# The last expert of a hybrid encoder layer: GpSimd multiplies seven output tiles by the final norm's weight, VectorE scales them

## The chip, the cores and the metric

The kernel runs on one core of one Trainium2 chip. The metric is the device time of one execution in microseconds, from its start to its end on the chip. A profile is one further execution with the hardware profiler on; its own time is given beside the times of the runs. The core's engines are TensorE (PE, matrix products; PEld its weight load), VectorE (DVE), ScalarE (ACT), GpSimd (POOL) and SyncE (SP, which here only issues DMAs). Each runs its own list of instructions; they meet at semaphores alone.

## What is computed

A layer over 1536 tokens of width 1024 (1024 of a prompt, 512 of a sample): attention of two kinds, an output projection added to the input, a mixture of 16 experts in which each expert picks its tokens, and a final norm. What matters here is the end:

```
def rmsnorm(x, g, eps=RMS_EPS):
    y = xf * lax.rsqrt(jnp.mean(xf * xf, axis=-1, keepdims=True) + eps)
    return (y * g.astype(jnp.float32)).astype(x.dtype)

# expert e, with its 128 + 64 tokens idx and their gates
h = silu(xg @ w_gate) * (xg @ w_up)
y = (h @ w_down) * gate
out = zeros.at[idx].add(y)

x = x + expert_choice_moe(rmsnorm(x, norm2), ...)
return rmsnorm(x, final_norm)
```

All is float32. The kernel keeps that precision by splitting a factor in two parts, a rounded one and the rest, and adding the products of the parts.

## The kernel before, in words

The kernel has stages: projections, attention, output projection with router, experts. The change is in the last, the function `experts`, and there in the last of 16 experts (`x.is_last`). Each engine has its own program in it (`@block.tensor`, `.vector`, `.scalar`, `.gpsimd`, `.sync`), and the order in each is written out by hand.

One expert on each engine. TensorE makes gate and up products for eight blocks f of the hidden width (L2148, L2150), then in `output_half(x, 0)` and `output_half(x, 1)` the two halves of the output's columns (L2167 to L2171). Weights come in 12 units; a unit u is rounded by ScalarE (`split_rounded`, L1980) and the rest formed by VectorE (`split_rest`, L1781), two instructions each, both of 128x1024. Units 8 and 9 serve the first output half, 10 and 11 the second. VectorE and ScalarE go through 16 steps z: in steps 1 to 8 they take the products of block z-1 (`move` L1985 and L1986, `sums` L1787 and L1790), form the hidden values (`silu` L2003, `hidden` L1796, `round_hidden` L2007, `hidden_rest` L1803), and between them they split units. The first matmul of `output_half(x, 0)` waits until `hidden_rest(5)` is done, the seventh and eighth block of it for `hidden_rest(6)` and `(7)`; each of the four quarters waits for its unit.

An expert's rows are normally scattered with an add into `x2` in HBM. The last expert does it another way. When expert 14's rows are in (about 1700 us), SyncE loads `x2` as twelve tiles of 128 rows (`load_final`, L1665); tiles 0 to 2 go to `own_rows`, 3 to 11 to the buffers of the raw weights as they come free. For each tile t ScalarE sums the squares (`final_square`, L2012), adds epsilon for three tiles at once (`add_final_eps`, L2018), GpSimd takes the power -0.5 of the three (`final_roots`, L1740), VectorE multiplies the tile by root and weight in one instruction in place (`final_scale`, L1848), and SyncE stores it to `y` in the order of t (L1680). The weight is scaled once, in step 6 (L1951). Tiles are scaled in steps 8 (0 to 2), 11 (3 to 5), 14 (6 to 8) and after the steps (9 to 11).

The rows of the last expert itself are wrong in these tiles, and are done anew: GpSimd gathers their `x2` rows (L1753, in `finish`), VectorE adds the expert's output to them for columns 0 to 511 and 512 to 1023 (`finish_rows(x, 0)` and `(x, 1)`, L1859, L1861, L1865), ScalarE sums their squares (`row_square`, L2040, with `scale_output`, L1993, for the rows that come from another block), GpSimd takes the root (`row_roots`, L1746), VectorE scales them (`finish_scale`, L1870), and GpSimd scatters them over `y` (L1762), after all twelve tiles are stored.

Of the kernel before, what the change touches and what calls it, by code (L numbers as in the profile page):

```python
# [25 lines left out]
ALU = mybir.AluOpType  # L26
# [3 lines left out]
P = 128  # L30
D = 1024
# [3 lines left out]
TILES = N // P  # L35
# [30 lines left out]
RMS_EPS, SUBLN_EPS = 1e-6, 1e-5  # L66
# [3 lines left out]
class Program:  # L70
# [10 lines left out]
    def sem(self, name, stack):  # L81
        return stack.enter_context(self.nc.semaphore(name))
# [59 lines left out]
def projections(p):  # L142
# [18 lines left out]
    with ExitStack() as st:  # L161
# [37 lines left out]
        norm1_loaded = sem("norm1_loaded")  # L199
        x_loaded = [sem(f"x_loaded{k}") for k in range(TPC)]  # L200
        slab_loaded = [sem(f"slab_loaded{i}") for i in range(2)]
        ident_zeroed = sem("ident_zeroed")
        ident_ready = sem("ident_ready")
        squared = sem("squared")
        eps_added = sem("eps_added")
        rstd_ready = sem("rstd_ready")
# [51 lines left out]
        with nc.Block() as block:  # L258
# [63 lines left out]

            @block.gpsimd
            def _(pool):
                pool.memset(p.minus_half[:, :], -0.5).then_inc(ident_zeroed, 1)
                pool.memset(p.d_eps[:, :], D * RMS_EPS).then_inc(ident_zeroed, 1)
                pool.memset(p.ident[:, :], 0.0).then_inc(ident_zeroed, 1)
                pool.memset(p.o_eps[:, :], P * SUBLN_EPS).then_inc(ident_zeroed, 1)
                pool.wait_ge(ident_zeroed, 4)
                pool.affine_select(out=p.ident[:, :], in_=p.ident[:, :], compare_op=ALU.not_equal, fill=1.0,  # L330
                                   base=0, pattern=[[-1, P]], channel_multiplier=1).then_inc(ident_ready, 1)

                def rstd(c, k):
                    t = TPC * c + k
                    pool.wait_ge(squared, t + 1)
                    ge(pool, xn_ready, t - TPC + 1)
                    pool.tensor_tensor(small[:, k:k + 1], small[:, k:k + 1], p.d_eps[:, :], ALU.add
                                       ).then_inc(eps_added, 1)
                    pool.wait_ge(eps_added, t + 1)
                    pool.tensor_tensor(small[:, TPC + k:TPC + k + 1], small[:, k:k + 1], p.minus_half[:, :],  # L340
                                       ALU.pow).then_inc(rstd_ready, 1)

                for k in range(TPC):
                    rstd(0, k)

                def spread_bias(h):
                    if h < DA_HEADS:
                        dst = d["da_rows"][h].rearrange("(p c) -> p c", c=DA_ROW)
                        src = d["bias_rows"][h, 0:DA_ROW]
                    else:  # L350
                        dst = d["wa_rows"][h - DA_HEADS].rearrange("(p c) -> p c", c=WA_ROW)
                        src = d["bias_rows"][h, DA_ROW:BIAS_COLS]
                    pool.dma_start(dst, src.partition_broadcast(P)).then_inc(bias_spread, 16)

                def body(c, more):
                    for row in range(Q_ROWS):
                        if row == Q_ROWS // 2 and more:
                            for k in range(TPC):
                                rstd(c + 1, k)
                        if row == Q_ROWS // 2 and c == 0:  # L360
                            pool.wait_ge(bias_kept, BIAS_COLS // 512)
                            pool.dma_start(d["bias_rows"], bias_rows).then_inc(bias_rows_stored, 16)
                        s = row // 2 + 2 if row < 4 else row // 2 + 4
                        g, j = groups(s)[row % 2]
                        pool.wait_ge(bank_free[bank_of(c, g)], bank_use(c, g) + 2)
                        for m in range(2):
                            for part in range(2):
                                at = (2 * m + part) * P
                                dst = q_v[row, bass.ds(TPC * c, TPC), :, at:at + P].rearrange("b d q -> d b q")
                                src = q_stage[HD * m:HD * (m + 1), j, part, :].rearrange("p (b q) -> p b q", q=P)  # L370
                                pool.dma_start(dst, src).then_inc(q_stored[j], 16)  # L371
                        h = Q_ROWS * (c - 1) + row
                        if 0 <= h < BIAS_HEADS:
                            if h == 0:
                                pool.wait_ge(bias_rows_stored, 16)
                            spread_bias(h)
                over_chunks(pool, body)
                for j in range(2):
                    pool.wait_ge(q_stored[j], 64 * Q_ROWS // 2 * CHUNKS)
# [204 lines left out]
            @block.tensor  # L584
            def _(pe):
                pe.sem_inc(projected, CREDIT)
                pe.wait_ge(ident_ready, 1)

                def make_bias(n):
                    if n == 0:  # L590
# [862 lines left out]
def experts(p):  # L1453
# [32 lines left out]
    OWN_ROWS = 3  # L1486
    FINAL_GROUP = 3
    EARLY_SQUARES = {5: (0,), 6: (1,), 7: (2,)}
    SQUARES_IN_STEP = {8: (3, 4, 5), 11: (6, 7, 8), 14: (9, 10, 11)}
    FINAL_IN_STEP = {8: (0, 1, 2), 11: (3, 4, 5), 14: (6, 7, 8)}  # L1490
    FINAL_AFTER = (9, 10, 11)
    with ExitStack() as st:
        raw = p.sb("raw_weights", [P, RAW, KT, 2 * UNIT], stack=st)
        parts = p.sb("weight_parts", [P, PARTS, 2, KT, UNIT], F32R, stack=st)
# [61 lines left out]
        final_loaded = [sem(f"final_loaded{n}") for n in range(4)]  # L1556
        final_squared = sem("final_squared")
        final_eps_added = sem("final_eps_added")
        final_rstd = sem("final_rstd")
        final_normed = sem("final_normed")  # L1560
        final_stored = sem("final_stored")
# [81 lines left out]
        with nc.Block() as block:  # L1643
# [40 lines left out]
            def _(pool):  # L1684
# [49 lines left out]
                                       base=1 - length, pattern=[[1, P]], channel_multiplier=1).then_inc(flip_ready, 1)  # L1734
                fetch_first()

                def final_roots(group):
                    ts = slice(FINAL_GROUP * group, FINAL_GROUP * (group + 1))
                    pool.wait_ge(final_eps_added, group + 1)
                    pool.tensor_tensor(final_stats[:, 1, ts], final_stats[:, 0, ts],  # L1740
                                       p.minus_half[:, :].broadcast_to([P, FINAL_GROUP]), ALU.pow
                                       ).then_inc(final_rstd, 1)
# [6 lines left out]
                def finish():  # L1749
                    for g in range(2):  # L1750
                        pool.wait_ge(scattered[g], 16 * (EXPERTS - 1))
                    for g, (rows, n) in enumerate(((base_p, CAP_P), (base_s, CAP_S))):
                        pool.indirect_dma_start(rows, None, d["x2"],  # L1753
                                                bass.IndirectOffsetOnAxis(index[0:n, 1, g:g + 1], 0)
                                                ).then_inc(base_gathered, 16)
                    for group in range(TILES // FINAL_GROUP):
                        final_roots(group)
                    row_roots()
                    pool.wait_ge(final_stored, 16 * TILES)
                    for g, (y, n) in enumerate(((y_p, CAP_P), (y_s, CAP_S))):  # L1760
                        pool.wait_ge(row_normed, g + 1)
                        pool.indirect_dma_start(d["y"], bass.IndirectOffsetOnAxis(index[0:n, 1, g:g + 1], 0),  # L1762
                                                y[:, :], None).then_inc(rows_stored, 16)
                    pool.wait_ge(rows_stored, 32)
# [10 lines left out]
            def _(dve):  # L1775
# [69 lines left out]

                def final_scale(t):
                    dve.wait_ge(final_rstd, t // FINAL_GROUP + 1)
                    dve.scalar_tensor_tensor(final_rows(t), final_rows(t), final_stats[:, 1, t:t + 1], final_weight[:, :],  # L1848
                                             ALU.mult, ALU.mult).then_inc(final_normed, 1)

                def finish_rows(x, c):

# [71 lines left out]
                def step(x):  # L1924
                    for z in range(16):
# [23 lines left out]
                        if z == 6 and x.is_last:  # L1949
# [2 lines left out]
                                              ).then_inc(final_weight_scaled, 1)  # L1952
                            dve.wait_ge(final_weight_scaled, 1)
                        if x.is_last:
                            for t in FINAL_IN_STEP.get(z, ()):
                                final_scale(t)
                    if x.is_last:
                        for c in range(2):
                            finish_rows(x, c)
                        for t in FINAL_AFTER:  # L1960
                            final_scale(t)
                        for g in range(2):
                            finish_scale(g)
# [4 lines left out]
            def _(act):  # L1968
# [85 lines left out]
                def step(x):  # L2054
                    for z in range(16):
# [23 lines left out]
                        if x.is_last:  # L2079
                            for t in SQUARES_IN_STEP.get(z, ()):  # L2080
                                final_square(t)
                                if t % FINAL_GROUP == FINAL_GROUP - 1:
                                    add_final_eps(t // FINAL_GROUP)
                    if x.is_last:
                        for g in range(2):
                            row_square(g, 0)
                        scale_output(x, 1)
                        add_row_eps()
                        for g in range(2):
                            row_square(g, 1)  # L2090
                            sum_row_squares(g)
# [205 lines left out]
```

## Time and profile before

| | us |
|---|---|
| device time, median of 3 runs (lowest, highest) | 1767.46 (1764.76, 1769.88) |
| profiled execution, its own time | 1767.66 |
| span of that profile, first to last instruction | 1765.8 |
| TensorE matmul busy, share of the span | 1717.8, 97% |
| VectorE busy | 1192.7, 68% |
| ScalarE busy | 1074.2, 61% |
| GpSimd busy | 391.2, 22% |
| mean granted TensorE clock | 0.988 of full speed |

The rows further down are quoted from the page of the profile and from views of the trace. In a row of a timeline stand the start in us from the span's start, the duration in us (of all instructions that the row merges), the engine, the line of the kernel, the operation, what is written and read with shapes, and how many there are; in brackets the engine's idle time just before it and what ended that. `x` beside a name that was cut is the tensor `x2`. Spans on GpSimd are rough.

### The profile page before, as it was taken

The numbers are of one execution on the slowest core, as the hardware profiler recorded it, in microseconds if no ns is written. First come the engines' busy times: TensorE is split into PE (matmuls) and PEld (weight loads), VectorE is DVE, ScalarE is ACT, GpSimd is POOL, SyncE is SP. The second block draws the span as 40 slices with busy tenths as digits, with TensorE's granted clock in tenths as the row PEclk, the third lists the DMA queues.
The fourth block names the chain that finished last, engine by engine and source line by source line (L and its number), as shares of the span: only waits on it lengthen the run. The fifth ranks groups of instructions, "written<-read, shape, count | busy, mean of one in ns | idle before, by whom it ended". The sixth has DMA issues, their size and how long they took to land.

```text
span 1765.8 us, 30625 instructions
## 1 busy us (share of the span) xinstructions
PE 1717.8 (97%) x10812; PEld 1554.8 (88%) x10812; DVE 1192.7 (68%) x2367; ACT 1074.2 (61%) x2140; POOL 391.2 (22%) x552
## 2 busy tenths in 40 slices
PE   9999999899999989998999999999999999999994
PEld 9789898788888878887999999999999999999994
DVE  4442533488888972147777877787777877778776
ACT  4333333389999983332566756667666666666665
POOL 1322402255555542220110011100110011100112
PEclk9999999899999999998999999999999999999998
DMA  7556645665545742334786787867868678676885
GB/s 237 129 164 196 193 127 152 161 168 156 150 150 145 217 114 107 114 114 166 266 269 247 256 263 237 273 237 256 273 227 274 240 263 279 220 265 251 268 274 220
DMA packets 203488, 367.18 MB, mean 208 GB/s; under 512 B 39055, under 2 KB 64655, under 8 KB 202831
## 3 DMA queue, kind: packets, MB, share of 16 engines
q1 hardware_dynamic: 190268, 320.92, 54.3%
q0 software_dynamic: 13120, 44.96, 9.9%
q8 instruction: 59, 0.97, 0.2%
q14 instruction: 41, 0.34, 0.1%
HBM read 321.67 MB, written 50.45 MB: 211 GB/s over the span
## 4 chain that ended last, share of the span: by engine, by line
PE 48%; DVE 2%; DMA 2%; ACT 1%; POOL 1%; issue 0%; DVEq 0%; SPq 0%; ACTq 0%; POOLq 0%
PE psum L2148 21%; PE psum L2150 10%; PE psum L2167 3%; PE psum L2168 3%; PE psum L2169 3%; PE psum L2170 3%; PE psum L2171 3%; PE psum L2133 1%; DMA own_rows<-x 1%; DMA x<-y_s,index 0%; DVE raw_weights L1848 0%; DMA rows_s<-xn,tokens 0%; DVE weight_parts L1781 0%; ACT xT_e L2012 0%; POOL final_stats L1740 0%
## 5 line engine op out<-in xcount | busy, mean ns | idle before, releaser
L2148 PE MATMUL psum<-x_parts,weight_parts 128*128 128x384 f32 x2048 | 583.6, 359 | 0.0
L2150 PE MATMUL psum<-x_parts,weight_parts 128*128 128x192 f32 x2048 | 512.7, 250 | 0.0
L1781 DVE TENSOR_TENSOR weight_parts<-raw_weights,weight_parts 128x1024 fp32r<-128x1024 f32 x384 | 451.4, 1220 | 69.3 <-ACT weight_parts L1980 69.3
L1980 ACT ACTIVATE weight_parts<-raw_weights 128x1024 fp32r<-128x1024 f32 x384 | 381.8, 1055 | 23.5 <-DMA raw_weights<-in_w_gate 11.0
L2150 PEld LDWEIGHTS psum<-x_parts,weight_parts 128*128 128x128 f32 x2048 | 391.2, 191 | 0.6
L2148 PEld LDWEIGHTS psum<-x_parts,weight_parts 128*128 128x128 f32 x2048 | 384.4, 188 | 0.8
L603 PE MATMUL psum<-x_hi,w_parts 128*128 128x512 f32 x624 | 193.6, 390 | 0.0
L1721 POOL DMA_INDIRECT x<-y_p,index x15 | 24.1, 1609 | 640.4 <-DVE y_s L1843 640.4
L2007 ACT ACTIVATE h_parts<-up_sum 128x192 fp32r<-128x192 f32 x128 | 46.7, 365 | 169.8 <-DVE up_sum L1796 169.6
L1212 PE MATMUL psum<-w_o_parts,mixed_parts 128*128 128x512 f32 x576 | 140.8, 397 | 1.2 <-DVE w_o_parts L1349 1.2
L603 PEld LDWEIGHTS psum<-x_hi,w_parts 128*128 128x128 f32 x624 | 117.1, 188 | 26.9 <-issue 2.6
L842 POOL TENSOR_TENSOR logits_da<-logits_da 128x512 f32<-128x512 f32 (+1 forms) x96 | 103.7, 1102 | 147.8 <-DVE logits_da L928 147.8
L1212 PEld LDWEIGHTS psum<-w_o_parts,mixed_parts 128*128 128x128 f32 x576 | 105.6, 188 | 23.3 <-DVE w_o_parts L1349 1.1
L603 PE MATMUL psum<-x_lo,w_parts 128*128 128x512 f32 x312 | 121.5, 389 | 0.0
L1787 DVE TENSOR_TENSOR gate_sum<-psum,gate_sum 128x192 f32<-128x192 f32 x128 | 45.8, 358 | 101.3 <-ACT gate_sum L1985 101.3
L971 ACT ACTIVATE logits_da<-logits_da,stats 128x1024 f32<-128x1024 f32 (+1 forms) x96 | 95.9, 1003 | 25.8 <-DVE stats L898 25.8
L894 DVE CUSTOM_DVE_ANT_0 logits_da<-psum,bias_da 128x1024 f32<-128x1024 f32 (+1 forms) x94 | 94.3, 1040 | 23.3 <-PE psum L1036 20.0
L418 DVE TENSOR_TENSOR w_parts<-mixed,w_parts 128x2048 fp32r<-128x2048 f32 (+1 forms) x30 | 62.3, 2078 | 65.3 <-ACT w_parts L523 65.3
L371 POOL DMA_DIRECT2D q<-mixed x96 | 59.8, 630 | 193.9 <-DVE mixed L453 193.0
L2167 PE MATMUL psum<-weight_parts,h_parts 128*128 128x512 f32 x256 | 100.9, 394 | 1.0 <-DVE h_parts L1803 1.0
L2168 PE MATMUL psum<-weight_parts,h_parts 128*128 128x512 f32 x256 | 99.7, 389 | 0.0
L2169 PE MATMUL psum<-weight_parts,h_parts 128*128 128x512 f32 x256 | 99.7, 389 | 0.0
(221 smaller groups left out, 3127.9 us busy)
## 6 DMA issues: line engine op xcount, KB each, us to landing
raw_weights<-in_w_gate SPq DMA_DIRECT2D x32, 2048.0 KB, 7.8
raw_weights<-in_w_up SPq DMA_DIRECT2D x32, 2048.0 KB, 8.6
raw_weights<-in_w_down SPq DMA_DIRECT2D x32, 2048.0 KB, 8.9
mixed<-in_w_in SPq DMA_DIRECT2D x96, 256.0 KB, 4.3
q_parts<-q SPq DMA_DIRECT2D x188, 128.0 KB, 3.1
bias_da<-da_rows SPq DMA_DIRECT2D x31, 512.0 KB, 4.4
q<-mixed POOLq DMA_DIRECT2D x96, 128.0 KB, 3.1
mixed<-in_x SPq DMA_DIRECT2D x12, 512.0 KB, 6.9
```

The lines of the kernel that those rows point to most:

```text
L603: mm = pe.matmul(out, lhsT(kt), rhs(kt), start=(kt == 0 and i == 0), stop=(kt == KT - 1 and i == len(passes) - 1))
L842: pool.tensor_tensor(logits_da[:, it.slot, 0, cs], logits_da[:, it.slot, 0, cs], logits_da[:, it.slot, 1, cs], ALU.add).then_inc(combined, 1)
L894: dve.tensor_tensor_reduce(out, bank(p, 2 * m, width), bias, 1.0, -3.0e38, ALU.add, ALU.max, col(it, "max", 1, m)).then_inc(logits_ready, 1)
L971: act.activation(out, src, ACT.Exp, bias=col(it, "negmax", 1, m), accum_out=col(it, "sum", 1, m)).then_inc(exp_done, 1)
L1212: mm = pe.matmul(bank(p, 2 * i + c), mixed_parts[:, i, a, j, :], w_parts[:, b, j, c * 512:(c + 1) * 512], start=(j == 0 and k == 0), stop= ...
L1781: dve.tensor_tensor(part_half(u, 1, half), src, part_half(u, 0, half).bitcast(F32), ALU.subtract).then_inc(split, 1)
L1980: act.activation(part_half(u, 0, half), src, ACT.Copy).then_inc(rounded, 1)
L2148: pe.matmul(out.rearrange("p (h n) -> p h n", h=2), w[:, 0, k, cols], x_parts[:, k, :, :], start=(k == 0), stop=False)
L2150: mm = pe.matmul(out[:, 0:SLOTS], w[:, 1, k, cols], x_parts[:, k, 0, :], start=False, stop=(k == KT - 1))
L2167: pe.matmul(down_bank(0, c), h_hi, w_hi[:, n, :], start=first, stop=False)
L2168: pe.matmul(down_bank(0, c), h_hi, w_lo[:, n, :], start=False, stop=False)
L2169: pe.matmul(down_bank(0, c), h_lo, w_hi[:, n, :], start=False, stop=last)
```

## The change

It does four things, all in the last expert, and a fifth that only renames.

1. For tiles 0, 1, 2, 3, 4, 6 and 7 GpSimd multiplies the tile by the final weight in place (`weigh`), once the weight is scaled and the tile's squares are summed. In GpSimd's program these stand ahead of and between the roots: 0, 1, 2, roots of group 0, 3, 4, roots 1, 6, 7, roots 2, roots 3.
2. `final_scale` waits for that on these tiles, and multiplies by the root alone. Tiles 5 and 8 to 11 stay as they were.
3. VectorE's `finish_rows(x, 0)` goes to step 11, ahead of the scaling of tiles 3 to 5; `finish_rows(x, 1)` stays behind the steps.
4. On ScalarE the square of tile 8 goes from step 11 to step 14, behind `scale_output(x, 0)`; `scale_output(x, 1)` goes ahead of the first two `row_square`.
5. Two semaphores of the first stage, `ident_zeroed` and `ident_ready`, become one, `ident_step`, with the counts adjusted; a new one, `final_weighed`, is added here.

```
-    SQUARES_IN_STEP = {8: (3, 4, 5), 11: (6, 7, 8), 14: (9, 10, 11)}
+    SQUARES_IN_STEP = {8: (3, 4, 5), 11: (6, 7), 14: (8, 9, 10, 11)}
     FINAL_IN_STEP = {8: (0, 1, 2), 11: (3, 4, 5), 14: (6, 7, 8)}
     FINAL_AFTER = (9, 10, 11)
+    WEIGHED_BY_POOL = (0, 1, 2, 3, 4, 6, 7)
...
+                def weigh(t):
+                    if t == 0:
+                        pool.wait_ge(final_weight_scaled, 1)
+                    pool.wait_ge(final_squared, t + 1)
+                    pool.tensor_tensor(final_rows(t), final_rows(t), final_weight[:, :], ALU.mult
+                                       ).then_inc(final_weighed, 1)
...
-                    for group in range(TILES // FINAL_GROUP):
-                        final_roots(group)
+                    for t in (0, 1, 2):
+                        weigh(t)
+                    final_roots(0)
+                    for t in (3, 4):
+                        weigh(t)
+                    final_roots(1)
+                    for t in (6, 7):
+                        weigh(t)
+                    final_roots(2)
+                    final_roots(3)
                     row_roots()
...
                 def final_scale(t):
                     dve.wait_ge(final_rstd, t // FINAL_GROUP + 1)
-                    dve.scalar_tensor_tensor(final_rows(t), final_rows(t), final_stats[:, 1, t:t + 1], final_weight[:, :],
-                                             ALU.mult, ALU.mult).then_inc(final_normed, 1)
+                    if t in WEIGHED_BY_POOL:
+                        dve.wait_ge(final_weighed, WEIGHED_BY_POOL.index(t) + 1)
+                        dve.tensor_scalar(final_rows(t), final_rows(t), final_stats[:, 1, t:t + 1], None, ALU.mult
+                                          ).then_inc(final_normed, 1)
+                    else:
+                        dve.scalar_tensor_tensor(final_rows(t), final_rows(t), final_stats[:, 1, t:t + 1],
+                                                 final_weight[:, :], ALU.mult, ALU.mult).then_inc(final_normed, 1)
...
                         if x.is_last:
+                            if z == 11:
+                                finish_rows(x, 0)
                             for t in FINAL_IN_STEP.get(z, ()):
                                 final_scale(t)
                     if x.is_last:
-                        for c in range(2):
-                            finish_rows(x, c)
+                        finish_rows(x, 1)
                         for t in FINAL_AFTER:
                             final_scale(t)
...
                     if x.is_last:
+                        scale_output(x, 1)
                         for g in range(2):
                             row_square(g, 0)
-                        scale_output(x, 1)
                         add_row_eps()
```

## Rows read from the trace of the kernel before

**Rows 1.** Page: busy time, share of the span and instructions of each engine
```profile
PE 1717.8 (97%) x10812; PEld 1554.8 (88%) x10812; DVE 1192.7 (68%) x2367; ACT 1074.2 (61%) x2140; POOL 391.2 (22%) x552
```

**Rows 2.** Timeline of TensorE: first and last down matmul of the last expert
```profile
1725.66 0.47 PE L2167 MATMUL psum<-weight_parts,h_parts 128*128 128x512 f32 x1 [1.04 <-DVE h_parts L1803]
...
1743.66 0.39 PE L2171 MATMUL psum<-weight_parts,h_parts 128*128 128x512 f32 x1
```

**Rows 3.** Chain that ended last, in order of time: start, us, what
```profile
1733.35 4.10 POOL final_stats L1740
...
1755.77 1.05 POOL y L1762
```

**Rows 4.** Timeline of VectorE in the last expert
```profile
1720.83 0.69 DVE L1951 TENSOR_SCALAR final_weight<-final_weight 128x1024 f32<-128x1024 f32 x1
...
1722.54 2.36 DVE L1781 TENSOR_TENSOR weight_parts<-raw_weights,weight_parts 128x1024 fp32r<-128x1024 f32 x2 [0.37 <-ACT weight_parts L1980]
...
1730.78 3.67 DVE L1848 SCALAR_TENSOR_TENSOR own_rows<-own_rows,final_stats,final_weight 128x1024 f32<-128x1024 f32 x3
1734.37 2.35 DVE L1781 TENSOR_TENSOR weight_parts<-raw_weights,weight_parts 128x1024 fp32r<-128x1024 f32 x2
1737.47 7.26 DVE L1848 SCALAR_TENSOR_TENSOR raw_weights<-raw_weights,final_stats,final_weight 128x1024 f32<-128x1024 f32 x6 [0.75 <-POOL final_stats L1740]
1744.65 0.74 DVE L1859 SCALAR_TENSOR_TENSOR y_p<-psum,gate,rows_p 128x512 f32<-128x512 f32 x1
...
1748.38 0.68 DVE L1865 TENSOR_TENSOR y_s<-y_s,y_rest 64x512 f32<-64x512 f32 x1 [0.30 <-ACT y_rest L1993]
1748.99 3.66 DVE L1848 SCALAR_TENSOR_TENSOR raw_weights<-raw_weights,final_stats,final_weight 128x1024 f32<-128x1024 f32 x3
```

**Rows 5.** Line L1680, the stores of the twelve tiles
```profile
DMA to landing us min/median/max: 2.6/2.8/3.1
```

**Rows 6.** VectorE's groups by form: count, busy us, mean ns, idle before
```profile
L1781 DVE TENSOR_TENSOR weight_parts<-raw_weights,weight_parts 128x1024 fp32r<-128x1024 f32 x384 | 451.4, 1220 | 69.3 <-ACT weight_parts L1980 69.3
L894 DVE CUSTOM_DVE_ANT_0 logits_da<-psum,bias_da 128x1024 f32<-128x1024 f32 x62 | 73.4, 1222 | 20.8 <-PE psum L1036 18.2 <-DMA bias_da<-da_rows 2.6
...
L928 DVE TENSOR_SCALAR logits_da<-logits_da,stats 128x1024 f32<-128x1024 f32 x32 | 24.1, 754 | 1.1
```

**Rows 7.** Line L1184 on GpSimd: ns min/median/max, first and last start
```profile
L1184 POOL TENSOR_TENSOR mixed_parts<-mixed,mixed_parts x11: 2364/2410/3445, 656.0 to 792.6; 128x1024 fp32r<-128x1024 f32 x11
```

**Rows 8.** Timeline of all engines in attention: GpSimd beside VectorE
```profile
449.13 2.53 POOL L842 TENSOR_TENSOR logits_da<-logits_da 128x512 f32<-128x512 f32 x2 [3.01 <-DVE logits_da L928]
...
450.89 1.22 DVE L894 CUSTOM_DVE_ANT_0 logits_da<-psum,bias_da 128x1024 f32<-128x1024 f32 x1
```

**Rows 9.** Timeline of ScalarE: square of tile 3, second `scale_output`
```profile
1729.32 1.05 ACT L2012 ACTIVATE xT_e<-raw_weights 128x1024 f32<-128x1024 f32 x1
...
1747.59 0.68 ACT L1993 ACTIVATE y_rest<-psum,gate 64x512 f32<-64x512 f32 x1
```

**Rows 10.** Timelines of VectorE (two answers) and GpSimd at 656 us
```profile
656.00 4.57 DVE L1349 TENSOR_TENSOR w_o_parts<-V,w_o_parts 128x1024 fp32r<-128x1024 f32 x2
...
657.13 3.44 DVE L1349 TENSOR_TENSOR w_o_parts<-V,w_o_parts 128x1024 fp32r<-128x1024 f32 x1
...
656.05 3.44 POOL L1184 TENSOR_TENSOR mixed_parts<-mixed,mixed_parts 128x1024 fp32r<-128x1024 f32 x1 [8.89 <-ACT mixed_parts L1273]
```

**Rows 11.** Stretches: us, busy PE, PEld, DVE, ACT, POOL, then PEclk, DMA share, GB/s
```profile
850.00:851.00 1.00, 1.00 (x13) 1.00 (x12) 0.27 (x1) 0.00 (x0) 0.00 (x0) 0.93 0.37 29
...
854.00:855.00 1.00, 1.00 (x7) 0.96 (x7) 1.00 (x3) 1.00 (x2) 0.00 (x0) 0.86 1.03 399
...
1748.50:1749.00 0.50, 0.00 (x0) 0.00 (x0) 0.50 (x2) 0.50 (x2) 0.00 (x0) 0.57 0.00 0
```

**Rows 12.** Timeline of GpSimd: roots of group 2, roots of the rows
```profile
1739.10 1.56 POOL L1740 TENSOR_TENSOR final_stats<-final_stats,minus_half 128x3 f32<-128x3 f32 x1 [1.67 <-ACT final_stats L2018]
...
1750.67 2.54 POOL L1746 TENSOR_TENSOR fix_stats<-fix_stats,minus_half 128x2 f32<-128x2 f32 x1 [5.23 <-ACT fix_stats L2029]
```

More of the change, by code:

```diff
@@ L201, in projections @@
         slab_loaded = [sem(f"slab_loaded{i}") for i in range(2)]
-        ident_zeroed = sem("ident_zeroed")
-        ident_ready = sem("ident_ready")
+        ident_step = sem("ident_step")
         squared = sem("squared")
@@ L324, in _ @@
             def _(pool):
[L325 to L329, printed above, removed]
+                pool.memset(p.minus_half[:, :], -0.5).then_inc(ident_step, 1)
+                pool.memset(p.d_eps[:, :], D * RMS_EPS).then_inc(ident_step, 1)
+                pool.memset(p.ident[:, :], 0.0).then_inc(ident_step, 1)
+                pool.memset(p.o_eps[:, :], P * SUBLN_EPS).then_inc(ident_step, 1)
+                pool.wait_ge(ident_step, 4)
                 pool.affine_select(out=p.ident[:, :], in_=p.ident[:, :], compare_op=ALU.not_equal, fill=1.0,
-                                   base=0, pattern=[[-1, P]], channel_multiplier=1).then_inc(ident_ready, 1)
+                                   base=0, pattern=[[-1, P]], channel_multiplier=1).then_inc(ident_step, 1)
                 def rstd(c, k):
@@ L586, in _ @@
                 pe.sem_inc(projected, CREDIT)
-                pe.wait_ge(ident_ready, 1)
+                pe.wait_ge(ident_step, 5)
                 def make_bias(n):
@@ L1558, in experts @@
         final_eps_added = sem("final_eps_added")
+        final_weighed = sem("final_weighed")
         final_rstd = sem("final_rstd")
```

## Prediction

> **What bounds the kernel now.** Read the page's table of busy time first: TensorE is busy for 97% of the span [rows 1]. But its last matmul starts at 1743.66 us [rows 2], and 22.1 us pass from there to the end of the span at 1765.8. The change touches only the last expert, so the second view is the chain that ended last, in order of time. From 1733 us on it no longer runs through TensorE: it goes over GpSimd's roots (L1740, L1746), VectorE's scalings (L1848, L1870) and GpSimd's scatters; two of its rows stand in [rows 3]. Third, VectorE's timeline: from 1737.47 to 1752.65 it has no gap over 0.3 us. Six tiles take 7.26 us, `finish_rows` for both halves runs from 1744.65 to 1748.99, three more tiles take 3.66 [rows 4]. Fourth, the stores: a tile lands 2.8 us after its issue [rows 5], so tile 11 (scaled at 1752.65) lands at about 1755.5, and GpSimd, which waits for all stores, issues the first scatter at 1755.77 [rows 3]. From the end of tile 11 to the scatter it is thus 3.12 us, and 10.0 us more to the end. So VectorE's own stream sets the end, and TensorE's last matmul comes second: `finish_rows(x, 1)` could run at 1744.1, and ran two microseconds later, as the second half of the 4.3 us.
>
> **What the change takes from VectorE.** Seven of the twelve scalings become a `tensor_scalar`. The three-operand form takes 1.28 us and one follows another every 1.20 us [rows 4]; a `tensor_scalar` of 128x1024 with a pointer as its scalar takes 0.75 [rows 6], about 0.67 in a stream, since VectorE's instructions overlap by some 0.08. Saved: 7 x 0.53 = 3.7 us, of which tiles 3, 4, 6 and 7 (2.1 us) lie in the gapless part. `finish_rows(x, 0)` moves ahead of tile 3; its operands (`down`, the gathered rows) are there by 1735, so it fills time or moves it, at no cost. On ScalarE tile 8's square moves behind `scale_output(x, 0)`: the same work in another order, roots of group 2 ready 0.7 us later. `scale_output(x, 1)` moves ahead of two squares: before it ran at 1747.59, long after the last matmul [rows 9, 2]; now it is done at about 1745, and VectorE's 0.3 us wait for it [rows 4] and some 1.5 us of ScalarE's chain to the row roots go.
>
> **What it adds.** Seven GpSimd multiplications of 128x1024 from two SBUF tensors. The nearest row, the same engine, shape and number of inputs, takes 2.41 us (median of 11) [rows 7]; two additions of 128x512, also from two SBUF tensors, take 2.53 together [rows 8]. So 7 x 2.4 = 16.9 us on GpSimd, between 1721.6 (when VectorE has scaled the weight [rows 4]) and the end. GpSimd itself is nearly idle there. If that were all, see rival A.
>
> **Where the two engines meet.** One place in this trace has a GpSimd instruction of that size beside VectorE instructions with two SBUF inputs: 656 us. GpSimd's starts at 656.05 and takes 3.44 instead of 2.41; VectorE's next, started at 657.13, takes 3.44 instead of 1.22 [rows 6] and ends 1.1 us after GpSimd's [rows 10]. The reading: GpSimd stood until VectorE's running instruction was over (657.2), then VectorE stood for the whole of GpSimd's (2.27 us). Nothing overlapped. Where VectorE has one input in PSUM, it is not held: beside GpSimd's additions in attention it keeps its 1.22 us [rows 6, 8]. In the last expert VectorE's weight splits (L1781), `hidden` (L1796), `hidden_rest` (L1803), every final scaling and L1865 read two SBUF tensors. Whether the `tensor_scalar` is held, no row shows; I take it as held, with zero as the other bound (two of them, tiles 0 and 1 below, would be free and save up to 4 us of the sum).
>
> **The walk, with a hold of 2.27 us each.** Times of before in brackets.
> - Tile 0: GpSimd 1721.6 to 1724.0. VectorE's split, due at 1722.54, starts when that ends: +1.5.
> - Tile 1 gets its turn behind the first half of the split (1725.1 to 1727.3), tile 2 behind the second (1728.4 to 1730.6). `hidden(6)` ends at 1730.9, `hidden_rest(5)` (L1803) at 1731.4. TensorE waits for just this, as the releaser in its row says: `output_half` starts at 1731.5 (1725.66 [rows 2]), +5.8.
> - The hidden pieces, then ScalarE's rounding and squares come 5.95 us late: unit 10 is split at 1736.8 (1730.8, where the scalings begin [rows 4]), tile 3's square is done at 1736.4 (1730.45 with its accumulator [rows 9]).
> - Tiles 3 and 4 on GpSimd take turns with the scalings of 0 and 1: 1736.8 to 1739.1, 1739.8 to 1742.1. Scaling 2 ends at 1743.4. Tile 6 comes between the halves of unit 11 (1744.5 to 1746.8), which is split at 1747.9 (1736.72 [rows 4]). TensorE, whose two `output_half` took 18.4 us (1725.66 to 1744.05 [rows 2]), waits a little for it and ends at about 1752.5.
> - Tile 7 (1747.9 to 1750.2) holds only L1865, 1.0 us. `finish_rows(x, 0)` ends at 1750.9, tiles 3 to 5 at 1753.4, 6 to 8 at 1756.0, `finish_rows(x, 1)` at 1758.0, tiles 9 to 11 at 1761.6 (1752.65).
>
> Sum on VectorE: holds 1.5 + 5 x 2.27 + 1.0 = 13.9; less 3.7 for shorter scalings; less 1.05 for two waits of before that are swallowed (0.75 for the root, 0.3 for `y_rest`): +9.1, the walk gives +8.95. I take +9.0. The end hangs on tile 11 by the same 3.12 and 10.0 us. TensorE's delay is hidden: after 1752.5 VectorE still has 3.5 us before it asks for `down`. A clock drop is covered too: the granted clock fell to the lower level (1.2 GHz) 4.7 us after the last matmul, and around 850 us it was low for 3.2 us (the slices from 850.9 to 854.1) [rows 11]; a pause of 6.8 us in TensorE costs half of such a stretch, 1.6 us, which is less than the cover.
>
> **Who gets the next turn.** GpSimd's roots show both: the one at 1739.10 takes 1.56 and came in between two scalings [rows 12, 4]; those at 1733.35 (4.10) and 1750.67 (2.54) ended only 0.6 to 0.7 us after VectorE fell idle, passed over at two boundaries and at one [rows 3, 4, 12]. If VectorE always went first, tile 1 would wait for the gap at 1727.0, TensorE would start at 1727.1, but tiles 6 and 7 would come in at 1748.7 and 1751.1, the roots of group 2 stand behind them on GpSimd, VectorE would stand for them, and tile 11 would end at 1762.5: +9.9. Both ways the time is near +9, because GpSimd's 16.9 us and VectorE's work no longer lie beside each other.
>
> The Trainium skill ("SBUF — State Buffer", Who interferes with whom) states it as a rule that speaks against this change: the port pair that VectorE and GpSimd share is an exclusive lock for the whole instruction, a VectorE instruction with two SBUF inputs contends with a GpSimd one that reads SBUF, and so does a `tensor_scalar` in a 2-port mode. By its first-come order the sum is the walk's +9.0, by the rows where GpSimd was passed over +9.9; the 3.44 us pair agrees with the rule, the order of the roots only in part.
>
> **Rivals.**
> - A: no hold worth its name for these operands; GpSimd's work is free. Then tiles 0 to 2 are weighed by 1728.8, 3 and 4 by 1735.3, 6 and 7 by 1741.1, the roots of group 2 by 1742.0. VectorE scales 6 to 8 until 1744.6, `finish_rows(x, 1)` until 1746.6, 9 to 11 until 1750.2 instead of 1752.65: -2.45, 1765.2 us. For it: the unstretched 1.22 us in attention. Against: that instruction reads PSUM, and the one pair of the right kind stood still. This is the other side of zero; it decides if the splits at 1722.5 keep their 2.36 us [rows 4]. Chance 0.18.
> - B: holds, but on half the meetings: `tensor_scalar` is not held, or weighings fall into VectorE's gaps. Three holds and a half, 7.9, less 3.7 and 1.05: +3.1, 1770.8 us. Chance 0.2.
> - C: the forecast, holds at nearly each tile, in either order: +9.0. Chance 0.57.
> - D: worse, with two of the roots held as long as the one at 1733.35 (3.4 us more than the 0.7 in which a root ends once it has its turn), of which VectorE waits for some 4 us in all: +13, 1780.7 us. Chance 0.05.
>
> **How the numbers follow.** The profiled execution took 1767.66 us, 0.2 above the median, its span 1765.8 with 1.9 us around it. 1767.66 + 9.0 = 1776.7. The range takes in A (1765.2) and the second order and part of D: 1765 to 1780. What a measurement of this kernel can tell from no change is about 0.3%, 5.3 us: faster means under 1762.2, which no case gives, 0.04 for noise and a gain unseen; slower means above 1772.8, C and D and a piece of B, 0.65; the rest is within, 0.31.
>
> **What would show it.** In the profile of the changed kernel: L1781 at 1722 to 1728 with single instructions of 3.4 us; GpSimd's multiplications at 2.4 or, waiting, 3.4; TensorE's gap ahead of its first down matmul grown from 1.04 us to 4 to 7; tile 11 scaled at about 1761. Wrong if the splits keep 1.22 us each, if the gap stays at 1 us, or if the `tensor_scalar` takes 1.28 (then no 3.7 us are saved and A becomes about zero).

## The result, and the profile after

| | before | after |
|---|---|---|
| device time, median | 1767.12 us (6 runs) | 1776.31 us (6 runs) |
| ratio, 95% interval | | 1.005 (1.004 to 1.0061) |
| profiled execution, its own time / its span | 1767.66 / 1765.8 | 1776.04 / 1774.2 |
| TensorE matmul busy | 1717.8 us | 1717.9 us |
| VectorE busy | 1192.7 us | 1201.9 us |
| GpSimd busy | 391.2 us | 411.7 us |
| TensorE's last matmul starts | 1743.66 | 1751.90 |
| tile 11 scaled | 1752.65 | 1760.87 |

The change makes the kernel 9.2 us slower (0.5%); 1776.7 was forecast. VectorE is busy for 9.2 us more, although seven of its instructions became shorter. The table of busy time alone says that much: something lengthens VectorE's instructions. (That the engines meet at semaphores alone, as the first section puts it, will turn out to be too little said.) The line numbers of the kernel after are higher by some 15 to 22 (L1797 is the split L1781 of before, L1812 `hidden`, L1819 `hidden_rest`, L1866 and L1869 the two forms of scaling, L1886 the addition L1865, L1742 the new multiplication, L1748 the roots).

The timeline of VectorE in the kernel after, to be laid beside [rows 4]:

```profile
1722.70 5.84 DVE L1797 TENSOR_TENSOR weight_parts<-raw_weights,weight_parts 128x1024 fp32r<-128x1024 f32 x2 [0.37 <-ACT weight_parts L2002]
1728.46 2.49 DVE L1812 TENSOR_TENSOR up_sum<-up_sum,gate_sum 128x192 f32<-128x192 f32 x1
...
1736.54 6.38 DVE L1866 TENSOR_SCALAR own_rows<-own_rows,final_stats 128x1024 f32<-128x1024 f32 x3
1742.84 4.57 DVE L1797 TENSOR_TENSOR weight_parts<-raw_weights,weight_parts 128x1024 fp32r<-128x1024 f32 x2
1747.33 0.74 DVE L1880 SCALAR_TENSOR_TENSOR y_p<-psum,gate,rows_p 128x512 f32<-128x512 f32 x1
1747.99 0.73 DVE L1882 SCALAR_TENSOR_TENSOR y_s<-psum,gate,rows_s 64x512 f32<-64x512 f32 x1
1748.76 1.45 DVE L1886 TENSOR_TENSOR y_s<-y_s,y_rest 64x512 f32<-64x512 f32 x1
1750.14 1.40 DVE L1866 TENSOR_SCALAR raw_weights<-raw_weights,final_stats 128x1024 f32<-128x1024 f32 x2
...
1757.21 3.66 DVE L1869 SCALAR_TENSOR_TENSOR raw_weights<-raw_weights,final_stats,final_weight 128x1024 f32<-128x1024 f32 x3
```

The split of unit 9 takes 5.84 us where it took 2.36, `hidden` of 128x192 takes 2.49 where its usual length is 0.35, three short scalings take 6.38. Beside them, GpSimd's timeline of the same kernel:

```profile
1721.76 8.97 POOL L1742 TENSOR_TENSOR own_rows<-own_rows,final_weight 128x1024 f32<-128x1024 f32 x3 [17.95 <-DVE final_weight L1972]
...
1736.30 5.40 POOL L1742 TENSOR_TENSOR raw_weights<-raw_weights,final_weight 128x1024 f32<-128x1024 f32 x2 [4.59 <-ACT xT_e L2034]
...
1742.94 6.72 POOL L1742 TENSOR_TENSOR raw_weights<-raw_weights,final_weight 128x1024 f32<-128x1024 f32 x2
```

Each of VectorE's long instructions ends a little less than its own usual length behind a multiplication of GpSimd: the halves of the split 1.08 us behind (usual 1.22), `hidden` 0.21 (0.35), the held scalings 0.55 (0.74). They look as if they had stood until GpSimd was nearly done and had then run as always. The last of the seven runs from 1746.29 to 1749.67: beside it the two instructions that read PSUM (and one SBUF tensor) keep 0.74 and 0.73 us, and the addition of two SBUF tensors takes 1.45 instead of 0.68.

TensorE's first down matmul, and the clock in two stretches after its pause (columns as in [rows 11]), also after:

```profile
1731.43 0.76 PE L2189 MATMUL psum<-weight_parts,h_parts 128*128 128x512 f32 x1 [6.41 <-DVE h_parts L1819]
```

```profile
1728.00:1729.00 1.00, 0.00 (x0) 0.00 (x0) 1.00 (x2) 0.00 (x0) 1.00 (x1) 0.52 0.00 0
...
1734.00:1735.00 1.00, 1.00 (x4) 0.75 (x4) 0.73 (x1) 1.00 (x2) 0.00 (x0) 0.57 0.00 0
```

The wait for `hidden_rest` grew from 1.04 us [rows 2] to 6.41. The granted clock fell to the lower level (1.2 GHz) at about 1728.0 and came back at about 1734.9: 6.8 us, of which TensorE stood idle for the first half and worked for 3.4 us, which cost it 1.7.

**One yardstick.** The last expert begins at slightly different times in each execution (the split of unit 9 at 1722.54 before, 1722.70 after, 1720.29 to 1723.50 in the runs below). So profiles are compared from the start of that split to the end of the span: 43.26 us before, 51.50 after, +8.24. The span is printed to 0.1 us, so these figures are good to 0.05.

### The profile page after: what moved, and what is told of

Same layout as the page of the kernel before. It is cut to its first block, busy times and chain, and to the rows that moved or that the text cites. A ratio compares the mean times of both kernels' runs of the same rounds, so it can differ in the third digit from the quotient of the medians.

```text
span 1774.2 us, 30640 instructions
## 1 busy us (share of the span) xinstructions
PE 1717.9 (97%) x10812; PEld 1554.3 (88%) x10812; DVE 1201.9 (68%) x2367; ACT 1074.1 (61%) x2140; POOL 411.7 (23%) x559
## 4 chain that ended last, share of the span: by engine, by line
PE 47%; DVE 3%; DMA 2%; issue 1%; ACT 1%; POOL 0%; DVEq 0%; SPq 0%; POOLq 0%; ACTq 0%
PE psum L2170 21%; PE psum L2172 10%; PE psum L2189 3%; PE psum L2190 3%; PE psum L2191 3%; PE psum L2192 3%; PE psum L2193 3%; PE psum L2155 1%; DMA own_rows<-x 1%; DVE weight_parts L1797 1%; DMA x<-y_s,index 0%; DMA rows_s<-xn,tokens 0%; DVE own_rows L1866 0%; DVE top_at L1431 0%; DVE affT L1433 0%
## 5 line engine op out<-in xcount | busy, mean ns | idle before, releaser
L1797 DVE TENSOR_TENSOR weight_parts<-raw_weights,weight_parts 128x1024 fp32r<-128x1024 f32 x384 | 456.9, 1233 | 69.6 <-ACT weight_parts L2002 69.5
```

The costliest lines, as they stand in the source:

```text
L1797: dve.tensor_tensor(part_half(u, 1, half), src, part_half(u, 0, half).bitcast(F32), ALU.subtract).then_inc(split, 1)
```

## The experiments

The question is not whether the time was lost, but what lost it: that VectorE is held while both engines read operands from SBUF (the forecast's own case, called theory H below), that VectorE waits for GpSimd's results, or the new order. All runs are built on the changed kernel; `before beside it` is the kernel before, measured beside that run.

| run | median, us | before beside it | ratio, 95% | split to end, us |
|---|---|---|---|---|
| after | 1776.31 | 1767.12 | 1.005 (1.004, 1.0061) | 51.50 |
| moves_alone | 1767.82 | 1767.04 | 1.0005 (0.9996, 1.0014) | 43.21 |
| weigh_alone | 1778.15 | 1767.04 | 1.006 (1.0045, 1.0075) | 53.03 |
| aside_two | 1777.71 | 1767.04 | 1.006 (1.0045, 1.0075) | 53.10 |
| aside_none | 1767.79 | 1767.04 | 1.0004 (0.9995, 1.0013) | 43.21 |
| aside_one | 1776.18 | 1767.41 | 1.0047 (1.0031, 1.0062) | 52.09 |
| first_three | 1773.76 | 1767.41 | 1.0036 (1.0022, 1.0049) | 49.70 |
| turn_for_root | 1767.15 | 1767.41 | 1.0 (0.9991, 1.0009) | 42.33 |

**The moves alone (moves_alone).**

```
-    WEIGHED_BY_POOL = (0, 1, 2, 3, 4, 6, 7)
+    WEIGHED_BY_POOL = ()
...
-                    for t in (0, 1, 2):
-                        weigh(t)
                     final_roots(0)
-                    for t in (3, 4):
-                        weigh(t)
                     final_roots(1)
-                    for t in (6, 7):
-                        weigh(t)
                     final_roots(2)
```

> The change without its multiplications: no tile is weighed by GpSimd, VectorE scales all twelve by root and weight as before; only the moves of finish_rows(x, 0), of tile 8's square and of scale_output(x, 1) are left. Theory H (VectorE is held while GpSimd's two-input multiplication runs): nothing holds VectorE, the splits keep 2.36 us for two, TensorE's gap ahead of its first down matmul is 1.0 us, and the time is 0.3 to 0.5 us under the kernel before (the 0.3 us wait for y_rest is gone), about 1766.8 us. Rival M (the moves in the order cost the time): 1770 us or more.

Measured: no difference in time, 43.21 us against 43.26 in the profile. The moves don't cost the time: rival M falls. The small gain that was expected, 0.3 to 0.5 us, did not come either. VectorE and GpSimd in this run:

```profile
1736.61 3.66 DVE L1863 SCALAR_TENSOR_TENSOR raw_weights<-raw_weights,final_stats,final_weight 128x1024 f32<-128x1024 f32 x3
1741.02 3.67 DVE L1863 SCALAR_TENSOR_TENSOR raw_weights<-raw_weights,final_stats,final_weight 128x1024 f32<-128x1024 f32 x3 [0.75 <-POOL final_stats L1748]
```

```profile
1737.49 3.50 POOL L1748 TENSOR_TENSOR final_stats<-final_stats,minus_half 128x3 f32<-128x3 f32 x1 [2.31 <-ACT final_stats L2034]
```

Before, VectorE waited 0.75 us for a root ahead of tile 3 [rows 4]; now that root ends beside `finish_rows(x, 0)`, and the next one, asked for between two scalings, takes 3.50 us and makes VectorE wait 0.75 us ahead of tile 6. The wait moved on; with 0.23 us for the first half's `y_rest`, VectorE waits for 0.98 us in all, where it waited for 1.05 before.

**The multiplications alone (weigh_alone).** `finish_rows`, tile 8's square and `scale_output` go back to their places of before; GpSimd's seven multiplications and the short scalings stay.

```
-    SQUARES_IN_STEP = {8: (3, 4, 5), 11: (6, 7), 14: (8, 9, 10, 11)}
+    SQUARES_IN_STEP = {8: (3, 4, 5), 11: (6, 7, 8), 14: (9, 10, 11)}
...
-                            if z == 11:
-                                finish_rows(x, 0)
...
```

> The multiplications and the shorter scalings alone, with finish_rows, the squares and scale_output where they stood before. Theory H: +9 to +10 us against before, about 1777 us, the same holds as in the changed kernel. Rival M: near 1767 us.

Measured: 11.1 us over before in the medians, above the 9 to 10 that were expected, and 9.8 in the profile. The multiplications carry the whole loss, and more than it: with them, the moves are worth 1.5 us (53.03 to 51.50). The trace has most of it in one place:

```profile
1747.99 3.55 DVE L1866 TENSOR_SCALAR raw_weights<-raw_weights,final_stats 128x1024 f32<-128x1024 f32 x2
```

Without the moves the last multiplication falls on tile 3's scaling, which is held for 2.14 us (2.88 instead of 0.74); with them it falls on `finish_rows(x, 0)`, whose PSUM readers are not held, and costs 0.77. Another 0.3 us are the wait for `y_rest`, which is there as before; 0.1 us goes the other way behind tile 11.

**Two inputs aside (aside_two).** GpSimd multiplies the final weight with itself into a buffer that nobody reads, at the same seven places; VectorE scales all tiles by root and weight and waits for none of it. (In this run and the next two `WEIGHED_BY_POOL` is empty, and `aside` is the tensor `affT`.)

```
-                    pool.tensor_tensor(final_rows(t), final_rows(t), final_weight[:, :], ALU.mult
+                    n = (0, 1, 2, 3, 4, 6, 7).index(t)
+                    if n:
+                        pool.wait_ge(final_weighed, n)
+                    pool.tensor_tensor(aside[:, :], final_weight[:, :], final_weight[:, :], ALU.mult
                                        ).then_inc(final_weighed, 1)
```

> The changed kernel, but GpSimd's seven multiplications take the final weight twice and write into a buffer that nobody reads (128x1024, two SBUF inputs), and VectorE scales all tiles by root and weight as before, waiting for no weighing. The output is complete; the seven products are extra work. Theory H: VectorE is held all the same, and without the 3.7 us saved by the shorter scalings: 1778 to 1780 us, splits of unit 9 with single instructions of 2.5 and 3.4 us. Rival W (VectorE is late because it waits for the weighed tiles): nobody waits, so about 1767 us.

Measured: 1777.71. VectorE's split and `hidden` in this run:

```profile
1721.60 4.87 DVE L1801 TENSOR_TENSOR weight_parts<-raw_weights,weight_parts 128x1024 fp32r<-128x1024 f32 x2 [0.36 <-ACT weight_parts L2006]
1726.40 2.04 DVE L1816 TENSOR_TENSOR up_sum<-up_sum,gate_sum 128x192 f32<-128x192 f32 x1
```

The holds are there with no result to wait for: rival W falls. They are smaller than expected. `hidden` is 1.69 us over its 0.35 here and 2.14 after. GpSimd's instruction is shorter as well: the shortest of the seven takes 1.89 us, that of the changed kernel 2.42, which may be because both operands are the same tensor (no run tells this apart). It may explain why the median is 0.3 us under the lower end of what was expected, 1778 to 1780.

**Nothing read aside (aside_none).** The same places, three memsets of 128x768 for each multiplication.

```
-                    pool.tensor_tensor(final_rows(t), final_rows(t), final_weight[:, :], ALU.mult
-                                       ).then_inc(final_weighed, 1)
+                    n = (0, 1, 2, 3, 4, 6, 7).index(t)
+                    for i in range(3):
+                        if 3 * n + i:
+                            pool.wait_ge(final_weighed, 3 * n + i)
+                        pool.memset(aside[:, 0:768], 1.0).then_inc(final_weighed, 1)
```

> As the run with two inputs aside, but each of the seven multiplications is replaced by three memsets of 128x768 into the buffer that nobody reads: about 2.3 us of GpSimd work each that reads nothing. Extra work, complete output. Theory H (the hold comes from both reading SBUF): no hold, splits 2.36 us for two, 1766 to 1768 us. Rival G (any GpSimd instruction of that length holds VectorE, reading or not): 1777 to 1780 us.

Measured: 1767.79, and 43.21 us from split to end, within rounding that of the moves alone. GpSimd and VectorE:

```profile
1720.63 7.25 POOL L1747 MEMSET affT<- 128x768 f32 x9 [18.55 <-DVE final_weight L1976]
...
1736.43 4.80 POOL L1747 MEMSET affT<- 128x768 f32 x6
```

```profile
1721.59 2.36 DVE L1801 TENSOR_TENSOR weight_parts<-raw_weights,weight_parts 128x1024 fp32r<-128x1024 f32 x2 [0.36 <-ACT weight_parts L2006]
1723.87 0.35 DVE L1816 TENSOR_TENSOR up_sum<-up_sum,gate_sum 128x192 f32<-128x192 f32 x1
```

GpSimd works for nearly all of the 7.25 us (nine memsets of 0.74 us), and VectorE's instructions keep 2.36 (two) and 0.35 us. For VectorE's two-input instructions it is harmless that GpSimd works and writes; that it reads is not. Rival G falls. No `tensor_scalar` ran beside the memsets, so for that form it is not shown.

**One input aside (aside_one).** Two copies of 128x1024 for each multiplication, in the same form (the lines that are added):

```
+                    for i in range(2):
+                        if 2 * n + i:
+                            pool.wait_ge(final_weighed, 2 * n + i)
+                        pool.tensor_copy(aside[:, :], final_weight[:, :]).then_inc(final_weighed, 1)
```

> As the run with two inputs aside, but each of GpSimd's seven multiplications is replaced by two copies of 128x1024 from the final weight into the buffer that nobody reads: one SBUF input each. Extra work, complete output. Theory H in its strict form (what holds VectorE's two-input instruction is that GpSimd reads, with one input or two): each copy holds about its own length, splits of unit 9 take 4 us or more for two, and the time is 1772 to 1779 us. Rival R (only a GpSimd instruction with two inputs holds): 1766 to 1769 us as with the memsets.

Measured: 1776.18.

```profile
1723.11 3.21 DVE L1801 TENSOR_TENSOR weight_parts<-raw_weights,weight_parts 128x1024 fp32r<-128x1024 f32 x2 [0.37 <-ACT weight_parts L2006]
1726.24 1.18 DVE L1816 TENSOR_TENSOR up_sum<-up_sum,gate_sum 128x192 f32<-128x192 f32 x1
1727.35 2.43 DVE L1823 TENSOR_TENSOR h_parts<-up_sum,h_parts 128x128 fp32r<-128x128 f32 x4
...
1752.70 3.68 DVE L1873 SCALAR_TENSOR_TENSOR raw_weights<-raw_weights,final_stats,final_weight 128x1024 f32<-128x1024 f32 x3 [2.85 <-POOL final_stats L1752]
```

```profile
1743.25 1.37 POOL L1747 COPY affT<-final_weight 128x1024 f32<-128x1024 f32 x1
...
1745.86 4.89 POOL L1747 COPY affT<-final_weight 128x1024 f32<-128x1024 f32 x1
```

A copy takes 1.04 us undisturbed, and `hidden` beside one is held for 0.83 (1.18 instead of 0.35). One input is enough: rival R falls. The second fence shows the other side: a copy asked for at 1745.86, while three scalings follow each other, comes to its turn only behind them (4.89 us), the root behind it is late, and VectorE then waits 2.85 us for it. So, in this run, the loss has two forms, VectorE held, or GpSimd passed over and VectorE waiting for what stands behind on GpSimd. The split, though, was only 0.85 us over its 2.36: the range of expected time was met, the 4 us for the split were not.

**Three tiles only (first_three).**

```
-    WEIGHED_BY_POOL = (0, 1, 2, 3, 4, 6, 7)
+    WEIGHED_BY_POOL = (0, 1, 2)
```

with the calls of `weigh` for 3, 4, 6 and 7 taken out.

> The changed kernel with only tiles 0 to 2 weighed by GpSimd and scaled by the shorter form; all others as before, the moves kept. Theory H: the three holds delay hidden(6) and TensorE's first down matmul as in the changed kernel (+5.8 us), tiles 0 to 2 then scale in 2.1 us instead of 3.7, and VectorE's end is 3.6 to 4.4 us later than before: about 1771 us. Rival T (TensorE's delay, not VectorE's stream, makes the loss): TensorE's delay is here as large as in the changed kernel, so the loss would be as large too, 1776 us.

Measured: 1773.76, 6.4 us over before, between the two theories. The three holds are as large as in the changed kernel (5.82 and 2.49 us for the split and `hidden`), and the short scalings take 2.07 us for three, unheld. But then VectorE waits:

```profile
1737.33 2.07 DVE L1862 TENSOR_SCALAR own_rows<-own_rows,final_stats 128x1024 f32<-128x1024 f32 x3
1740.81 2.36 DVE L1793 TENSOR_TENSOR weight_parts<-raw_weights,weight_parts 128x1024 fp32r<-128x1024 f32 x2 [1.41 <-ACT weight_parts L1998]
1744.28 0.75 DVE L1876 SCALAR_TENSOR_TENSOR y_p<-psum,gate,rows_p 128x512 f32<-128x512 f32 x1 [1.10 <-PE psum L2189]
```

It is 1.41 us early for unit 11, because ScalarE's rounding comes behind the late `hidden` and its squares: the 1.6 us that the short scalings saved are worth nothing there. And it waits 1.10 us for TensorE's first output half, which started 5.6 us late (counted from the split) and worked at the lower clock from 1732.2 to about 1737.9, 2.9 us lost. The slice in which the clock came back:

```profile
1737.50:1738.00 0.50, 0.50 (x3) 0.41 (x2) 0.50 (x2) 0.50 (x1) 0.00 (x0) 0.56 0.00 0
```

The expected 3.6 to 4.4 left both waits out; with them it is about 6.5. So theory H named the cause, and its sum for this run was wrong; rival T is partly right: with three tiles TensorE's delay does reach VectorE. The clock decided that: without the 2.9 us, an estimate from the same rows, the first half would have been ready before VectorE asked for it.

**A turn for the root (turn_for_root).** No weighing; the PSUM reader for `y_s` goes to where the root is due.

```
                             if z == 11:
-                                finish_rows(x, 0)
+                                finish_rows(x, 0, (0,))
+                            if z == 14:
+                                finish_rows(x, 0, (1,))
...
```

(part 0 is the instruction for `y_p`, part 1 the two for `y_s`.)

> No weighing; the moves alone, and of finish_rows(x, 0) only the instruction for y_p stays ahead of tile 3, the two for y_s go between tiles 5 and 6. Its first one reads PSUM and has one SBUF input. Theory H: the root of tiles 6 to 8, which GpSimd could not take between scalings (3.50 us and a wait of 0.75 on VectorE in the run with the moves alone), gets its turn beside that instruction, ends in under 2 us, and VectorE's wait of 0.75 us ahead of tile 6 is gone; from the start of unit 9's split to the end of the span 42.5 us instead of 43.2, in device time 0.7 us, less than can be measured. Rival N (the root is slow by itself): it takes 3 us or more and the wait stays.

Measured: 42.33 us from split to end, 0.9 under before. GpSimd's root of tiles 6 to 8 takes 0.91 us instead of 3.50, and VectorE no longer waits ahead of tile 6:

```profile
1739.18 0.91 POOL L1748 TENSOR_TENSOR final_stats<-final_stats,minus_half 128x3 f32<-128x3 f32 x1 [2.32 <-ACT final_stats L2039]
```

```profile
1740.49 0.74 DVE L1879 SCALAR_TENSOR_TENSOR y_s<-psum,gate,rows_s 64x512 f32<-64x512 f32 x1
1741.27 0.68 DVE L1883 TENSOR_TENSOR y_s<-y_s,y_rest 64x512 f32<-64x512 f32 x1
1741.87 3.66 DVE L1863 SCALAR_TENSOR_TENSOR raw_weights<-raw_weights,final_stats,final_weight 128x1024 f32<-128x1024 f32 x3
```

The wait went, but not quite as thought: the root began at 1739.18 and ended at 1740.09, before the PSUM reader at 1740.49, so it came in at the boundary of two scalings, and neither grew over its 1.28 us. That the order of instructions gave it its turn is thus not shown; that the root is not slow by itself is, and rival N falls. In device time the run is level with before (ratio 1.0, 0.9991 to 1.0009): a gain of 0.9 us can't be told from none. It is the shortest of the versions from split to end and clearly faster than the changed kernel, and no version measured beats the kernel before in device time.

## Why the prediction was right, step by step

- **What bounds it.** VectorE's stream up to tile 11 set the end, before and after: tile 11 ended 8.06 us later, counted from the split, the span 8.24. From tile 11 to the first scatter it was 3.27 us (3.12 before), from there 10.06 to the end.
- **Held, one for one.** This was read from a single pair of rows at 656 us [rows 10], and was the step that decided. It held at all seven tiles. One pair could not show that it would hold everywhere; the forecast put 0.57 on that. The holds, each as VectorE's duration less its usual one:

| tile | held instruction | forecast, us | measured, us |
|---|---|---|---|
| 0 | split of unit 9, first half | 1.5 | 2.56 - 1.22 = 1.34 |
| 1 | split of unit 9, second half | 2.27 | 3.35 - 1.22 = 2.13 |
| 2 | `hidden(6)` | 2.27 | 2.49 - 0.35 = 2.14 |
| 3 | scaling 0 | 2.27 | 2.89 - 0.75 = 2.14 |
| 4 | scaling 1 | 2.27 | 2.90 - 0.75 = 2.15 |
| 6 | split of unit 11, second half | 2.27 | 3.43 - 1.22 = 2.21 |
| 7 | L1886 | 1.0 | 1.45 - 0.68 = 0.77 |
| sum | | 13.9 | 12.9 |

- **The short scaling.** It takes 0.74 us and saves the 3.7 us that were put down. That it is held too, which no row of before showed and which was assumed, is right: 2.89 us beside a multiplication.
- **The sum.** 12.9 less 3.7 less 1.05 is 8.1 (tile 11: 8.06 later). The forecast of 9.0 was 0.9 too high against this profile, since each hold was taken 0.13 us too long and the last 0.23. Some of it was in the reading: VectorE's own row in the pair gives 3.44 less 1.22, 2.22 us, not 2.27. The medians differ by 9.2; the 1 us between them and the profile is within the spread of the runs (1774.7 to 1779.82). So it is partly luck that the median came within 0.4 us of the 1776.7; the sum itself was off by 0.9.
- **TensorE.** Start of the down matmuls forecast 1731.5, measured 1731.43; last matmul forecast at about 1752.5, its end 1752.29; the cost of the low clock 1.6 us, measured 1.7. The agreement is luck: the forecast took half of a low stretch of 3.2 us (3.4 by the slices of [rows 11]), the stretch was 6.8 us, and its first half fell into the pause. In `first_three`, with a stretch of the same 6.8 us, TensorE worked through 5.7 of it and lost 2.9. In the changed kernel the delay was hidden behind VectorE, as said, because VectorE asked for the second half of `down` only at 1755.18.
- **Who gets the turn.** Forecast as open, with the same result either way. In the changed kernel GpSimd's multiplications always got the next turn, in the order of the walk. With copies (aside_one) one was passed over for 4.9 us, and the time came out as long, though there without the shorter scalings.
- **The moves.** Put at a small gain. Alone they gain nothing that can be told from rounding (43.21 against 43.26): the waits they took away, 1.05 us, came back as 0.75 at the next root and 0.23 for `y_rest`. The 1.5 us taken from ScalarE's chain to the row roots bought nothing either: VectorE still stood 0.59 us for that root (0.60 before). Beside the multiplications they are worth 1.5 us, because the last one then falls on instructions that read PSUM. This second effect is in the walk (the hold of 1.0 for tile 7), though the text did not credit the moves with it.
- **Rivals.** A (no hold, 1765.2 us): its condition was met in the run with memsets, that is, for GpSimd work that reads nothing; its time was not tested, since no tile was scaled in the short form there. B needed free meetings or a free `tensor_scalar`, and there were none. D needed two roots held as long as 4.1 us; the longest in the changed kernel took 2.88, and VectorE waited for that one alone, 0.59 us.

The rule of the Trainium skill that was weighed ("SBUF — State Buffer", Who interferes with whom) agrees with these runs on who is held: a two-input VectorE instruction by a GpSimd instruction that reads (2.14 us), not by one that only writes (aside_none, 0.00), a PSUM reader not at all (0.74). A `tensor_scalar` is held too (2.14), as the page has it for one in a 2-port mode; which mode it ran in the trace does not say. "For the whole instruction" is more than was measured, 2.14 us of GpSimd's 2.42. On who goes first it agrees with the seven multiplications, and not with the copy that was passed over for 4.89 us.

## What to carry to other kernels

Moving two-input elementwise work from VectorE to an idle GpSimd could have paid here only beside VectorE instructions with an operand in PSUM, or beside none: elsewhere 2.4 us of GpSimd work held VectorE for 2.1 us to save it 0.5. Before such a move, look in the trace for one place where both engines already meet, and compare the durations there with the usual ones; one pair of rows gave this result to within 1 us. If GpSimd work has to stand there, put it beside PSUM readers: that alone was worth 1.4 us here.

## What the runs showed of the hardware

- A GpSimd multiplication of two SBUF tensors (128x1024, 2.42 us) holds a VectorE instruction with two SBUF tensors, and a `tensor_scalar` with one, for 2.14 us; one with an operand in PSUM keeps its time. So the two engines meet at SBUF as well as at semaphores.
- A GpSimd copy with one SBUF input holds VectorE's two-input instruction as well, for 0.83 us of its 1.04.
- Memsets on GpSimd, nine in 7.25 us, hold it not at all.
- A multiplication of a 128x1024 tensor with itself took 1.89 us on GpSimd, of two different ones 2.42.
- A small GpSimd instruction that reads SBUF has no duration of its own beside VectorE's two-input instructions: a root over 128x3 took 0.91, 1.56, 3.50 and 4.09 us in these runs. What decides who gets the next turn is not shown.
